# A hybrid decoder layer on eight cores: the second part of the state-space mixer moved to the next pair's MLP

### Which function is being tuned?

```python
score = einsum("bth,bths->bts", w, relu(qi . ki / 8))        # causal
idx   = top_k(score, 256)                                    # per query
attn  = softmax(q . k[idx] / 8 + rel_bias) @ v[idx]
xbc   = silu(causal_conv4(xbc) + conv_b)                     # -> xs, B, C
dt    = softplus(dt + dt_bias);  A = -exp(a_log)
L     = exp(segsum(dt * A))                                  # decays in a chunk of 128
y     = ((C B^T) * L) @ (xs * dt) + (C @ state) * exp(cumsum) + xs * d_skip
state = state * exp(total) + (B * exp(total - cumsum) * dt)^T @ xs
y     = rms_norm_per_group(y * silu(z)) * norm_w
mix   = concat(attn, y) @ w_out;   h = x + rms_norm(mix)
f     = square(relu(rms_norm(h) @ w_up)) @ w_down;   out = h + rms_norm(f)
```

### What was edited?

Stage S keeps its pieces 0 to 5. Its pieces for the two tiles become a new stage X of 20 pieces (10 per tile: 0 decays, 1 and 2 decay products on POOL, 2 the product with the state, 4 and 5 the matmuls of y and of the new state, 5 to 8 POOL's sums, gate and state, 8 group norm, 9 transpose). X of pair p-1 is put in step p: pieces 0 to 9 among I and U, 10 to 18 among the first half of AT and D, 19 after F. X's matmuls write to `be`, banks 2 and 3 (first tile) and 1 and 3 (second). For that, U uses two banks in place of four, and D goes through all rows of one half of its output, then of the other. AN is done tile by tile, with one buffer for x, so that its second tile's load is issued after the first tile's norm. What X needs for longer is doubled (`dt_sb`, `a_sb`, `sz`), `aT` no longer shares bytes with it; for the space the weight ring has 5 buffers, `xt`, `xbcT`, `mixT` are single, and the two constants of four copies are read with a stride of 0. The number of matmuls and of elementwise operations in the steps is unchanged but for the norm's small ones.

```diff
...
-N_RING = 6
+N_RING = 5
...
-    I4 = take(BF16, [128, 4, 128])
-    negl4_bf = take(BF16, [128, 4, 128])
+    negl_bf = take(BF16, [128, 128])
+    I4 = ident_bf.unsqueeze(1).broadcast_to([128, 4, 128])
+    negl4 = negl_bf.unsqueeze(1).broadcast_to([128, 4, 128])
...
-    dt_sb = sm(16).rearrange("p (a b) -> p a b", a=2)
-    a_sb = sm(16).rearrange("p (a b) -> p a b", a=2)
+    dt_sb = [sm(16).rearrange("p (a b) -> p a b", a=2) for _ in range(2)]
+    a_sb = [sm(16).rearrange("p (a b) -> p a b", a=2) for _ in range(2)]
...
-    xt = take(F32, [128, 2, 1024])
+    xt = take(F32, [128, 1024])
...
-    xbcT = [take(BF16, [128, 8, 259]) for _ in range(2)]
-    sz = take(F32, [128, 2, 512])
+    xbcT = take(BF16, [128, 8, 259])
+    sz = [take(F32, [128, 2, 512]) for _ in range(2)]
...
-    mixT = [take(BF16, [128, 8, 256]) for _ in range(2)]
+    mixT = take(BF16, [128, 8, 256])
...
-    aT_base = cur[0]
...
-    aT_end = cur[0]
-    cur[0] = aT_base
...
-    cur[0] = max(cur[0], aT_end)
...
-    def amid(inner, outer):
-        return outer[0:len(outer) // 2] + inner + outer[len(outer) // 2:]
+    def s_X(p, lo, hi):
+        return cut("X", p, 20)[lo:hi]
 
     order = []
     for p in range(NP + 2):
         pa = p + 1 if p + 1 < NP and not first(p + 1) else -1
+        up, dn = cut("U", p - 2, 16), cut("D", p - 2, 16)
         if first(p) or p >= NP:
-            order += amid(cut("AN", p, 1) + cut("ST", p - 1, 1),
-                          weave(s_AT(p - 1), cut("U", p - 2, 16) + cut("D", p - 2, 16))) + cut("F", p - 2, 1)
+            order += weave(s_AT(p - 1), weave(up, s_X(p - 1, 0, 10)) + weave(dn[0:8], s_X(p - 1, 10, 19))
+                           + cut("AN", p, 2) + dn[8:16])
+            order += cut("F", p - 2, 1) + s_X(p - 1, 19, 20)
             order += s_mix(p - 1, p if p < NP else -1)
-            order += s_I(p) + cut("T", p, 1) + cut("AN", pa, 1) + cut("SN", p, 1)
-            order += weave(cut("S", p, 15), s_mix(-1, pa))
+            order += s_I(p) + cut("T", p, 1) + cut("AN", pa, 2) + cut("SN", p, 1)
+            order += weave(cut("S", p, 6), s_mix(-1, pa)[0:9]) + s_mix(-1, pa)[9:]
         else:
-            order += amid(cut("ST", p - 1, 1), weave(s_I(p), cut("U", p - 2, 16))) + cut("T", p, 1)
-            order += amid(cut("AN", pa, 1) + cut("SN", p, 1), weave(s_AT(p - 1), cut("D", p - 2, 16)))
-            order += cut("F", p - 2, 1)
-            order += weave(cut("S", p, 15), s_mix(p - 1, pa))
+            order += weave(weave(s_I(p), up), s_X(p - 1, 0, 10)) + cut("T", p, 1)
+            both = weave(s_AT(p - 1), dn)
+            h = len(both) // 2
+            order += weave(both[0:h], s_X(p - 1, 10, 19))
+            order += weave(both[h:], cut("AN", pa, 2) + cut("SN", p, 1))
+            order += cut("F", p - 2, 1) + s_X(p - 1, 19, 20)
+            order += weave(cut("S", p, 6), s_mix(p - 1, pa)[0:9]) + s_mix(p - 1, pa)[9:]
...
-            blocks.append((BLK_DN + k, p_dn, 16 * p + k + 1))
+            blocks.append((BLK_DN + 2 * (k % 8) + k // 8, p_dn, 16 * p + k + 1))
...
+        def stage_X(p, k):
+            a, u, k = k // 10, 2 * p + k // 10, k % 10
+            lo, hi = ((2, 3), (1, 3))[a]
+            if k == 0:
+                pe.wait_ge(o_a, p + 1)
+                for b2, bk in enumerate((lo, hi)):
+                    pe.wait_ge(*b_free[bk])
+                    e.matmul(out=bb(bk), lhsT=ident_bf, rhs=negl4, start=True, stop=True)
+                    for hh in range(4):
+                        h = 4 * b2 + hh
...
+            elif k == 2:
+                pe.wait_ge(*b_free[hi])
...
+            elif k == 4:
+                pe.wait_ge(*b_free[lo])
...
+            elif k == 5:
+                pe.wait_ge(a_B, p + 1)
+                pe.wait_ge(o_Xd, u + 1)
...
+            elif k == 9:
+                pe.wait_ge(a_gn, 2 * (u + 1))
+                if a == 0:
+                    pe.wait_ge(*b_free[lo])
...
-            pe.wait_ge(*b_free[k % 4])
+            pe.wait_ge(*b_free[k % 2])
...
-            fg, nh = k // 2, k % 2
+            fg, nh = k % 8, k // 8
...
+        def stage_AN(p, a):
+            u = 2 * p + a
+            act.wait_ge(d_x, 16 * (u + 1))
+            act.wait_ge(p_xT, u - 1)
+            act.wait_ge(p_hnT, 2 * turned_before(p))
+            e.activation(out=xb[:, a, :], in_=xt, func=AF.Square, accum_out=ss[:, a:a + 1]).then_inc(a_xnorm, 1)
+            act.wait_ge(a_xnorm, 3 * u + 1)
+            e.activation(out=sd[:, a:a + 1], in_=ss[:, a:a + 1], func=AF.Ln, scale=1.0 / 1024,
+                         bias=eps).then_inc(a_xnorm, 1)
+            act.wait_ge(a_xnorm, 3 * u + 2)
+            e.activation(out=rstd[:, a:a + 1], in_=sd[:, a:a + 1], func=AF.Exp, scale=-0.5).then_inc(a_xnorm, 1)
+            act.wait_ge(a_xnorm, 3 * u + 3)
+            e.activation(out=xb[:, a, :], in_=xt, func=AF.Copy, scale=rstd[:, a:a + 1]).then_inc(a_xb, 1)
...
+            elif k == 8:
+                act.wait_ge(o_y, 2 * (u + 1))
+                act.wait_ge(p_ssdT, u - 1)
+                for g in range(2):
...
+                                 func=AF.Copy, scale=rsg[:, g:g + 1]).then_inc(a_gn, 1)
+                act.wait_ge(o_H, u + 1)
+                act.wait_ge(p_yoff, u + 1)
+                e.activation(out=flat(Hbf), in_=flat(H_sb), func=AF.Copy).then_inc(a_Hbf, 1)
...
-            pool.wait_ge(p_H, 2 * min(p + 2, NP))
...
+        def load_x(u):
+            sp.wait_ge(a_xb, u)
+            e.dma_start(out=xt, in_=x_d[u * 128:(u + 1) * 128, :]).then_inc(d_x, 16)
...
```

More of the change, by code:

```diff
@@ L643, in stage_S @@
         def stage_S(p, k):
-            xk = xbcT[p % 2]
+            xk = xbcT
             if k in (0, 1):
@@ L1168, in setup @@
             e.tensor_copy(out=convb_bf, in_=convb32[0:1, 0:768])
-            for r4 in range(4):
-                e.tensor_copy(out=I4[:, r4, :], in_=csetup[:, CS_IDENT:CS_IDENT + 128])
-                e.tensor_copy(out=negl4_bf[:, r4, :], in_=csetup[:, CS_NEGL:CS_NEGL + 128])
+            e.tensor_copy(out=negl_bf, in_=csetup[:, CS_NEGL:CS_NEGL + 128])
             for h in range(8):
```

346 lines of the change are left out of this document (154 added, 192 removed).

### Where does the old version spend its time?

The page is one execution under the profiler, slowest core; times in us unless marked ns, Lnnn a source line. Parts: engine busy times, 40 slices in busy tenths (PEclk is TensorE's granted clock), DMA queues, the critical chain, the costliest instruction groups (busy, mean ns, idle before and its releaser), DMA issues.

```text
span 3212.5 us, 46294 instructions; the slowest of 8 cores (3192.2 to 3212.5 us)
## 1 busy us (share of the span) xinstructions
PE 2257.5 (70%) x14573; PEld 1381.4 (43%) x14573; DVE 1782.5 (55%) x3138; ACT 1557.5 (48%) x2687; POOL 1126.2 (35%) x931
## 2 busy tenths in 40 slices
PE   1002669696978877686687879786968787785767
PEld 0002445454545453543435555545444453533424
DVE  1000176476786969799200537384867969799100
ACT  2212564646455454645445454645455554645441
POOL 0221342525253341524323353525152431615223
PEclk9999789897979888898888989888979888897887
DMA  6998236464545442442344656555545543442445
GB/s 188 314 324 298 95 112 203 145 203 145 185 150 177 145 157 98 158 144 92 109 150 161 217 166 194 179 165 162 178 145 171 164 151 114 145 123 79 121 143 183
DMA packets 141040, 526.46 MB, mean 164 GB/s; under 512 B 15361, under 2 KB 18433, under 8 KB 138754
## 3 DMA queue, kind: packets, MB, share of 16 engines
q1 hardware_dynamic: 134210, 498.86, 49.6%
q0 software_dynamic: 6592, 24.64, 1.9%
HBM read 480.45 MB, written 42.99 MB: 163 GB/s over the span
## 4 chain that ended last, share of the span: by engine, by line
PE 49%; ACT 14%; DVE 13%; DMA 8%; issue 8%; POOL 7%; ACTq 0%; SPq 0%; DVEq 0%; POOLq 0%
PE be L780 13%; PE be L793 11%; DVE arena L1244 7%; PE be L521 5%; DMA arena<-w_down 5%; PE be L758 4%; PE al L622 4%; DVE arena L1211 3%; PE al L638 3%; PE al L619 2%; ACT arena L970 1%; POOL arena L1383 1%; DMA arena<-w_in 1%; PE al L675 1%; POOL arena L1392 1%
## 5 line engine op out<-in xcount | busy, mean ns | idle before, releaser
L1244 DVE TENSOR_SCALAR_CACHE_REDUCE arena<-arena 128x384 int8<-128x384 f32 (+6 forms) x728 | 1045.5, 1473 | 0.6 <-issue 0.6
L1211 DVE SCALAR_TENSOR_TENSOR arena<-arena 128x512 f32<-128x512 f32 (+3 forms) x320 | 260.6, 818 | 789.8 <-ACT arena L957 769.9
L780 PE MATMUL be<-arena 128*128 128x256 bf16 x4096 | 514.6, 285 | 68.6 <-ACT arena L942 67.2
L970 ACT ACTIVATE arena<-al 128x1024 bf16<-128x1024 f32 x272 | 278.5, 1024 | 497.6 <-PE al L622 330.2
L793 PE MATMUL be<-arena 128*128 128x512 bf16 x2048 | 492.9, 389 | 0.0
L780 PEld LDWEIGHTS be<-arena 128*128 128x128 bf16 x4096 | 406.3, 102 | 168.0 <-issue 98.2
L1420 POOL TENSOR_TENSOR arena<-arena 128x512 bf16<-128x512 f32 x256 | 295.4, 1154 | 414.5 <-ACT arena L1110 414.5
L1403 POOL TENSOR_TENSOR arena<-arena 128x512 bf16<-128x512 f32 x32 | 40.6, 1268 | 861.2 <-ACT arena L979 861.2
L793 PEld LDWEIGHTS be<-arena 128*128 128x128 bf16 x2048 | 205.6, 100 | 257.9 <-issue 40.6
L1110 ACT ACTIVATE arena<-be 128x512 f32<-128x512 f32 x256 | 152.7, 597 | 249.8 <-PE be L780 231.5
L521 PE MATMUL be<-arena 128*128 128x256 bf16 x2048 | 266.7, 290 | 8.1 <-ACT arena L1084 5.4
(11 more groups left out here) (177 smaller groups left out, 3321.3 us busy)
## 6 DMA issues: line engine op xcount, KB each, us to landing
arena<-wblk SPq DMA_DIRECT2D x752, 512.0 KB, 4.4
arena<-x SPq DMA_DIRECT2D x64, 512.0 KB, 7.1
arena<-w_up SPq DMA_DIRECT2D x8, 2048.0 KB, 36.2
arena<-w_down SPq DMA_DIRECT2D x8, 2048.0 KB, 37.0
out<-arena SPq DMA_DIRECT2D x32, 512.0 KB, 3.7
arena<-w_in SPq DMA_DIRECT2D x8, 1408.0 KB, 20.3
wblk<-arena POOLq DMA_DIRECT2D x20, 512.0 KB, 12.1
wblk<-arena POOLq DMA_DIRECT2D x8, 1024.0 KB, 18.4
```

The costliest lines, as they stand in the source:

```text
L780: mm = e.matmul(out=bb(k % 4)[:, f * 256:(f + 1) * 256], lhsT=wv[:, kc, f * 128:(f + 1) * 128], rhs=hnT[:, kc, :], start=(kc == 0), stop=( ...
L970: e.activation(out=flat(E_sb[n % 2]), in_=ab(0, 2), func=AF.Exp, scale=0.125).then_inc(a_E, 1)
L1211: e.scalar_tensor_tensor(out=Sc, in0=rr[n % 2][:, half, 0:wd], scalar=wI[p % 2][:, a, h:h + 1], in1=pert[:, c:c + wd] if h == 0 else Sc, o ...
L1244: e.tensor_scalar(out=junk8[:, a, 0:n], in0=S2[:, a, 0:n], scalar1=thr[:, a:a + 1], scalar2=None, op0=ALU.is_ge, op1=ALU.add, accum_out=cn ...
```

### How long did it take before?

| | |
|---|---|
| median of 3 runs | 3215.54 us |
| the profiled execution, its time | 3214.04 us |
| its span on the slowest core (core 7) | 3212.5 us |
| spans of the eight cores | 3192.2 to 3212.5 us |
| busy: PE, VectorE, ScalarE, POOL | 70%, 55%, 48%, 35% |
| weights prepared, until the first stage of the program's order | about 290 us |

### Faster or slower?

Change in run time: -3.3%.

The profiled execution of the changed kernel took 3107.1 us, a second one 3103.8; the kernel before took 3206.9 and 3215.5. The ratio is 0.967, 95% interval 0.961 to 0.973: faster, also by over 2%. (Some executions of either kernel show one die at a lower clock and are left out everywhere here.) The forecast was 3153 in 3090 to 3250, and 0.44 for this side.

The account below looks back on a forecast made before the run. No engine was full overall; PE filled the first stage and idled in the third. Gains and losses by stage summed to -61 us from 3214.0, giving 3153 us, range 3090 to 3250.

Parts of the forecast that it names:

- my sum: Whole kernel: stage gains and losses add to -61 us, giving 3153 us, own range 3125 to 3190; chance 0.50.
- POOL's work slips into the gaps: First stages: VectorE's turns mostly hidden, step 5's grows by about 4 us, not 8.5; 3100 us, chance 0.20.
- Third stage, -187: Mixer, w_out, next projection: with both tiles' chains out, 17 us less in each of 11 ordinary steps.
- First stage, +93: Indexer with MLP up: one tile's PE work and POOL operations taking turns with VectorE add 93 us over 11 steps.
- the clock comes back: Third stage and MLP up's first block: without long waits, up to 3.3 us more return in 13 steps; 3110 us, chance 0.12.
- Second stage, +33: Attention with MLP down: a tile's PE work and ScalarE delay, less the split norm's gain, cost 3 us a step.
- Steps 7 and 15, +13: Last steps of a sequence, VectorE-bound: first stage 10.3 us longer, T 4 us shorter, net +6.5 each.
- Step 8, -13: Step 8: X beside AT, U and D costs +7; S of pair 8 with A of pair 9 loses both chains, -20.
- Steps 0 and 1, -10: Start: -20 and -17 from chains removed, +22 for X of pair 0 in step 1, +5 for the second x.
- At no cost: Weight ring of 5, constants read with stride 0, single `mixT` and `xbcT`: nothing lost; a short ring would show load waits.
- T as the bound of ordinary steps: Ordinary steps: T cuts the third stage's gain only if the first stage costs 10 us more; inside the slower case.
- The chain shows in the full stages: First and second stages: a tile costs 19 and 8 us as PE waits on ScalarE and POOL; 3300 us, chance 0.18.

Follow-up runs that it names:

- experiment 3: Changed kernel with tile 0's decays, products, gate and state update back in its own step's third stage, tile 1 left under MLP down: 3086.8 us.
- experiment 1: Indexer's two-input sums on VectorE replaced by one-input multiplies: 3034.1 us on the changed kernel, 3195.9 us on the kernel before.
- experiment 4: Changed kernel with the next input's norm as one block again: 3213.4 us; kernel before with that norm spread alone: 3147.5 to 3157.6 us.
- experiment 2: Kernel before with one edit each: MLP up on two PSUM banks, 3211.9 us; five weight buffers instead of six, 3208.6 us.

### Why was the prediction right in sign and 46 us off?

The likeliest case was my sum at 3153; the time lies at the number of the case "POOL's work slips into the gaps" (3100), and only in part for its reason. The first stages came 35 us under my sum, the second 14, the tail 11, steps 7, 15 and 16 together 6; the start came 13 us over it, step 8 6 and the third stages 1. So the 46 us are what is left of larger misses that cancel in part.

**Third stage, -187: measured -185.8.** The total held, also step 5's 64.8 us (64 to 65 named). I took the chains of both tiles out as one thing, though, and never asked what each is worth: 3.2 us a step the first, and by difference 13.7 the second (experiment 3). A hint was in the earlier trace rows: both waits, 9.50 and 4.57, stand behind the second tile's chain, while the first has the projection beside it.

**First stage, +93: measured +58.2.** The mechanism is right; this is the term that was mis-sized most. I charged POOL 0.65 us for each of the indexer's operations, a full turn, on top of its own work; the timelines of experiment 1 show 0.44 us a POOL operation. In steps 2 to 6 and 10 to 14 the stage grew by 2 to 8.5 us where I had 5.5 to 11.5; only step 9's 4.7 is above its 4. MLP up's first block at full clock gives back 1.6 us (the case "the clock comes back", its smaller half; the z blocks still run slow). Step 7's 52.7 us for a forecast 52 is in part luck: 4.3 us of its growth of 10.8 are the late start behind T of pair 6, which I had not in the sum, and the same start makes step 15's 54.9. The sign I named, POOL busy over 0.65 of the stage, came (34.5 of 41.9), but with a stage of 41.9 and not 46. By the Trainium skill (SBUF — State Buffer, "SBUF: two separate sides") a VectorE operation with two SBUF inputs and a GpSimd one that reads SBUF exclude each other for the whole instruction. The trace agrees in kind: 1.48 us for a square of 1.04, 1121 ns for a sum that took 818. The worst case, VectorE always second, which I had put 6 us over my 52, isn't borne out: POOL's operations are stretched as well.

**Second stage, +33: measured +18.9.** Two terms. The tile: 622.9 less the 544.0 of the spread norm alone is 79 us, 7.2 a step, for the 5.8 (3.3 and 2.5) that I wrote. The norm: I credited 4 us a step, it gives 5.5, or 60 us, though I had the 5.58 us wait and the slow groups behind it in the earlier trace rows. My discount for the second x's load isn't settled by this, as that run keeps two buffers for x; in the changed kernel ScalarE does wait for it. Beside that I booked the edit as an offset inside a loss, where without it, in a kernel with one buffer for x, nothing of the gain is left (experiment 4). And the tile's price isn't even: step 9, whose attention is short, grew by 13.5 us and step 10 by 3.5.

**Steps 7 and 15, +13: measured +8.5** (6.3 as named, and 2.2). T of pair 7 is 5.0 us shorter, for the 4 that I took. **Step 8, -13: -6.9** on core 7, -9.4 in the mean of the others; on core 7 its first part grew by 10.7 (7 forecast), the rest fell by 17.6 (20). **Step 16, +10: +8.2.**

**Steps 0 and 1, -10: not there.** Step 2 starts at 480.8 us in the mean of the cores, 479.9 before. The cores differ by up to 17 us in it, and no run took it apart; it stays open.

**The tail, 0: measured -10.9, but not by the change.** Busy time of core 7 in it, before:

```profile
3126.70:3212.40 85.70, 68.91 (x384) 42.38 (x384) 0.00 (x0) 14.30 (x24) 25.94 (x20) 0.75 0.56 172
```

and after:

```profile
3030.60:3105.50 74.90, 58.05 (x384) 38.45 (x384) 0.00 (x0) 14.30 (x24) 25.97 (x20) 0.89 0.59 204
```

The work is the same and the granted clock 0.75 against 0.89. Six cores of the kernel before took 74.6 to 74.7 us for it; cores 6 and 7 had the dip. So 11 of the 107 us are no gain of the change.

**At no cost:** ring and banks, borne out each alone on the kernel before (experiment 2). In the changed kernel the sign that I had named for a short ring came all the same, PE waiting for `wblk`: 6.2 us in step 9, and 5.7 in step 8, where five buffers alone cost 5.8 and no time of the step. The kernel before has 1.3 in all. The single buffer for x, which isn't in my list, holds the weight loads up behind it.

**T as the bound of ordinary steps** I had counted only with a first stage 10 us longer than forecast. It came with a smaller one: T of pair 5 had 20.7 us left before the change and 2.7 after it, and T of pairs 6 and 14 ends 1.6 and 4.2 us inside the next step. T starts when the indexer ends, so what the first stage grows by moves T and the step's end alike, and all that the third stage loses comes out of T's room. I had 19 us of room and wrote that the sum uses 10 of it; it used 18. The price is the late start of steps 7 and 15.

"The chain shows in the full stages" didn't come in the stages where I put it, except in step 9 and, with both tiles there, in the run with both under MLP down.

### What carries over to other kernels?

Before moving a chain out of a stage, ask of each link which wait it ends: here the first tile's chain was worth 3.2 us a step and the second's, by difference, 13.7, and moving the first as well cost more than it gave. Look which other engine's work slows the work at the new place and is slowed by it: the sums on VectorE and the products on POOL stretched each other, for some 60 us of the run (68.7 less what the same edit gives where they don't meet, 8.7 to 10.4), though both engines had idle time. And a block on an in-order engine that stands in another engine's way is worth spreading before anything is moved: the small edit beside the large one gave 60 us alone, and without it the large one gave nothing. And a buffer given up for room can hold up more than its own load: behind the single x stood weights in the same queue.
